# Rotary tables on GpSimd instead of VectorE, two transfers reordered, and one signal for each compression weight

**Trace summary.** The page is one execution under the profiler, slowest core; times in us unless marked ns, Lnnn a source line. Parts: engine busy times, 40 slices in busy tenths (PEclk is TensorE's granted clock), DMA queues, the critical chain, the costliest instruction groups (busy, mean ns, idle before and its releaser), DMA issues.

```text
span 1086.6 us, 14126 instructions; the slowest of 8 cores (1079.1 to 1086.6 us)
## 1 busy us (share of the span) xinstructions
PE 1048.4 (96%) x5314; PEld 871.1 (80%) x5314; DVE 810.3 (75%) x1169; ACT 499.6 (46%) x762; POOL 101.0 (9%) x94
## 2 busy tenths in 40 slices
PE   5799999999999999999999999999999999998997
PEld 5688788888888888887788888788999866777886
DVE  4799958878877887478889687760044899898996
ACT  4454433233233323334344555322004888778774
POOL 0100000000000000000000213265100034300000
PEclk8899999999999999999999999999999999999999
DMA  8820556657557563496645763132135851189990
GB/s 252 289 88 1 191 196 202 214 195 251 204 184 249 198 220 118 156 303 209 223 155 165 222 188 103 54 119 68 36 117 194 277 226 40 41 280 337 348 331 20
DMA packets 64163, 197.39 MB, mean 182 GB/s; under 512 B 6624, under 2 KB 7776, under 8 KB 57056
## 3 DMA queue, kind: packets, MB, share of 16 engines
q1 hardware_dynamic: 64096, 196.49, 54.5%
HBM read 173.14 MB, written 21.23 MB: 179 GB/s over the span
## 4 chain that ended last, share of the span: by engine, by line
PE 78%; DVE 11%; DMA 5%; issue 2%; ACT 2%; SPq 2%; POOL 0%; POOLq 0%; DVEq 0%; ACTq 0%
PE ps L2359 11%; PE ps L2361 10%; PE ps L2360 10%; PE ps L2464 4%; PE ps L2466 4%; PE ps L2465 4%; PE ps L2582 4%; PE ps L2584 4%; PE ps L2583 4%; PE ps L2316 2%; PE ps L2318 2%; PE ps L2317 2%; PE ps L2523 2%; PE ps L2524 2%; PE ps L2525 2%
## 5 line engine op out<-in xcount | busy, mean ns | idle before, releaser
L2359 PE MATMUL ps<-r_main,r_z 128*128 128x512 f32 x616 | 241.8, 393 | 8.0 <-DVE r_main L1576 7.1
L2361 PE MATMUL ps<-r_main,r_z 128*128 128x512 f32 x616 | 240.9, 391 | 0.0
L2360 PE MATMUL ps<-r_main,r_z 128*128 128x512 f32 x616 | 240.7, 391 | 0.0
L882 ACT CAST r_z<-f_main 128x512 fp32r<-128x512 f32 x127 | 77.8, 620 | 173.1 <-PE ps L2361 137.1
L2359 PEld LDWEIGHTS ps<-r_main,r_z 128*128 128x128 f32 x616 | 116.4, 189 | 34.9 <-DVE r_main L1576 8.3
L2360 PEld LDWEIGHTS ps<-r_main,r_z 128*128 128x128 f32 x616 | 116.5, 189 | 24.1
L2361 PEld LDWEIGHTS ps<-r_main,r_z 128*128 128x128 f32 x616 | 116.2, 189 | 24.3
L2023 DVE TENSOR_TENSOR tile_float32r<-tile_float,tile_float32r 128x1024 fp32r<-128x1024 f32 x106 | 123.8, 1218 | 15.8 <-ACT tile_float32r L1162 15.6
L2464 PE MATMUL ps<-r_main 128*128 128x512 f32 x308 | 120.5, 391 | 2.2 <-DVE r_main L1825 1.4
L2466 PE MATMUL ps<-r_main 128*128 128x512 f32 x308 | 119.9, 389 | 0.0
L2465 PE MATMUL ps<-r_main 128*128 128x512 f32 x308 | 119.9, 389 | 0.0
(11 more groups left out here) (289 smaller groups left out, 1797.2 us busy)
## 6 DMA issues: line engine op xcount, KB each, us to landing
tile_float<-in_w_tail SPq DMA_DIRECT2D x53, 1024.0 KB, 11.3
f_main<-in_ada SPq DMA_DIRECT2D x56, 512.0 KB, 8.9
act_d<-f_main SPq DMA_DIRECT2D x77, 256.0 KB, 3.0
f_main<-act_d SPq DMA_DIRECT2D x35, 512.0 KB, 5.8
f_main<-in_wg SPq DMA_DIRECT2D x10, 1024.0 KB, 7.6
f_main<-in_wu SPq DMA_DIRECT2D x10, 1024.0 KB, 7.4
f_w<-in_wo SPq DMA_DIRECT2D x20, 512.0 KB, 4.7
f_r<-in_ada SPq DMA_DIRECT2D x16, 512.0 KB, 15.1
```

The costliest lines, as they stand in the source:

```text
L2359: pe.matmul(out, wh, hi, start=start, stop=False, skip_group_check=True)
L2360: pe.matmul(out, wh, lo, start=False, stop=False, skip_group_check=True)
L2361: return pe.matmul(out, wl, hi, start=False, stop=stop, skip_group_check=True)
```

**Timings so far.**

- median of 3 runs: 1089.16 us (1089.11 to 1224.94)
- profiled execution: 1088.38 us, span 1086.6 us on the slowest core (1079.1 to 1086.6 us)
- TensorE busy: 1048.4 us, 96% of the span
- VectorE busy: 810.3 us, 75%
- ScalarE busy: 499.6 us, 46%
- GpSimd busy: 101.0 us, 9%
- mean granted TensorE clock, slowest core: 0.990
- first matmul of the down product: 467.89 us
- the two compression weights, 1024 KB each: median 8.1 us from issue to landing
- positions, 512 KB: 14.6 us from issue to landing

**Task.**

```python
for l in range(DEPTH):                       # DEPTH = 1, D_MODEL = SEQ = 1024, D_FF = 2816
    h = modulate(rms_norm(x, g_ffn1[l]), sh1, sc1)
    x = x + 0.5 * ga1[:, None, :] * swiglu(h, w_gate1[l], w_up1[l], w_down1[l])
    h = modulate(rms_norm(x, g_mix[l]), sh2, sc2)
    y = hybrid_mixer(h, positions, ...)      # NSA heads, with rotary positions and compressed keys and values; FoX heads
    x = x + ga2[:, None, :] * y
    h = modulate(rms_norm(x, g_ffn2[l]), sh3, sc3)
    x = x + 0.5 * ga3[:, None, :] * swiglu(h, w_gate2[l], w_up2[l], w_down2[l])
return rms_norm(x, g_final)

def partial_rope(x, positions):
    half = ROPE_DIM // 2
    inv_freq = ROPE_THETA ** (-jnp.arange(half, dtype=jnp.float32) / half)
    ang = positions.astype(jnp.float32)[..., None] * inv_freq
    cos = jnp.cos(ang)[:, :, None, :]
    sin = jnp.sin(ang)[:, :, None, :]
    ...

def compress_blocks(kv, pe, w1, w2):
    ...
    return jax.nn.gelu(flat @ w1) @ w2       # w1: 2048 x 128, one for keys and one for values
```

**Change tried.** Three parts. The rotary tables are computed by GpSimd in one block, which begins once TensorE is done with group 16 of the down product (in the third of its seven products), with the same 23 operations; ScalarE takes the sines behind groups 26 and 27 instead of 24 and 25, and VectorE signs one table at group 29 instead of 28. In the DMA queue the loads of groups 5 and 6 now stand ahead of the positions, the stores of the last activation sums and the first four reloads of x. And the two compression weights signal on a semaphore each, where before both had to be there for the first of the two products.

```diff
--- before.py
+++ after.py
@@ -103,6 +103,7 @@
 X_AGAIN_BY = (7, 19, 31)
 D_SUM_OPS = {7: 1, 6: 2, 3: 1}
 D_SUM_AT = [sum(D_SUM_OPS.get(j, 0) for j, _, _ in D_GROUPS[:g + 1]) for g in range(D_N)]
+ROPE_FROM = 16
 D_E = (16, 17, 26, 27, 0, 1, 2, 3, 4, 5, 6)
 D_QUAD = {1: 1, 2: 3, 3: 2}
 D_SUM = (7, 5, 6, 4)
@@ -540,7 +541,7 @@
 
         p_ = {n: sem(f"p_{n}") for n in (
             "own_spilled", "k_in", "k_hi", "k_lo", "k_mm", "k_turned", "k_copied", "turn", "v_in", "v_hi", "v_lo", "v_fox_mm", "v_mm", "v_copied", "v_taken",
-            "own_moved", "tail_used", "w_high", "w_low", "w1_in", "pair", "blocks", "hid_mm", "hid", "cmp_mm", "cmp_out", "own_taken", "q_mm", "q_turned", "q_copied", "q_low", "q_pool", "q_high", "scaled", "st_high", "st_low",
+            "own_moved", "tail_used", "w_high", "w_low", "w1_in0", "w1_in1", "pair", "blocks", "hid_mm", "hid", "cmp_mm", "cmp_out", "own_taken", "q_mm", "q_turned", "q_copied", "q_low", "q_pool", "q_high", "scaled", "st_high", "st_low",
             "zeroed", "fl", "fl_exp", "f_mm", "cf", "mask", "fox_rows", "own_in",
             "scores", "max", "exp", "tr", "ev_act", "ev_dve", "pv", "sum", "o_act", "o_dve", "inv", "o_moved", "o_joined", "merge", "m_mm", "m_act", "m_dve",
             "y_act", "y_dve", "y_mm", "x2", "sq", "sq_mm", "std", "rstd", "h3u", "h3_hi", "h3", "silu", "act", "a_mm", "a_act", "a_dve", "x3", "final")}
@@ -689,9 +690,8 @@
                 act_store(last, 1)
                 down_load(4)
                 down_even(5)
-                sp.dma_start(part_f.bitcast(I32), aps["pos"].partition_broadcast(P)).then_inc(q_["pos"], 16)
-                sum_stores(last)
                 down_load(5)
+                down_load(6)
 
             def x_again(n, h, landed):
                 sp.dma_start(x[:, n, halves(h)], aps["xT"][n][:, halves(h)]).then_inc(landed, 16)
@@ -702,7 +702,9 @@
                 sp.wait_ge(nsem["hl"], 4 * len(X_ORDER))
                 for n in range(4):
                     x_again(n, 1, s["xin"])
-                for g in range(6, D_N):
+                sp.dma_start(part_f.bitcast(I32), aps["pos"].partition_broadcast(P)).then_inc(q_["pos"], 16)
+                sum_stores(PAIRS - 1)
+                for g in range(7, D_N):
                     down_load(g)
                     if 8 <= g < 12:
                         if g == 10:
@@ -804,7 +806,7 @@
 
             sp.wait_ge(p_["v_mm"], NT)
             for kv in range(2):
-                sp.dma_start(w1[kv], aps["w1"][kv]).then_inc(p_["w1_in"], 16)
+                sp.dma_start(w1[kv], aps["w1"][kv]).then_inc(p_[f"w1_in{kv}"], 16)
 
             sp.wait_ge(p_["blocks"], 5)
             sp.wait_ge(p_["k_copied"], 2)
@@ -1003,9 +1005,9 @@
 
                 for g in range(3, D_N):
                     down_high(g)
-                    if g in (24, 25):
-                        table = (rope_s, rope_c)[g == 25]
-                        act.wait_ge(q_["rope"], 1 + (g == 25))
+                    if g in (26, 27):
+                        table = (rope_s, rope_c)[g == 27]
+                        act.wait_ge(q_["rope"], 1 + (g == 27))
                         act.activation(table, table, ACT.Sin).then_inc(q_["sin"], 1)
                     if g == 27:
                         key_weight_high(0)
@@ -1416,6 +1418,32 @@
                     pool.wait_ge(p_["k_hi"], 2 * e + k + 1)
                     pool.tensor_tensor(k_lo[e % K_SLOTS][k], k_raw[:, halves(k)], k_hi[e % K_SLOTS][k].bitcast(F32), ALU.subtract).then_inc(p_["k_lo"], 1)
 
+            def rope_tables():
+
+                steps = [0]
+
+                def own(ins):
+                    steps[0] += 1
+                    ins.then_inc(q_["own"], 1)
+                    pool.wait_ge(q_["own"], steps[0])
+                pool.wait_ge(q_["pos"], 16 * 6)
+                for q in range(1, 4):
+                    pool.wait_ge(both["st"][q], 16 * PAIRS)
+                pool.wait_ge(both["dn"], DOWN_DONE[ROPE_FROM])
+                own(pool.tensor_copy(ang, part_f.bitcast(I32)))
+                own(pool.tensor_scalar(ang, ang, rope_k[:, 0:1], 1.0, ALU.mult, ALU.mult))
+                for k in range(2):
+                    r = (rope_s, rope_c)[k]
+                    own(pool.tensor_scalar(turns, ang, 0.15915494309189535, (0.0, 0.25)[k], ALU.mult, ALU.add))
+                    own(pool.tensor_scalar(turns, turns, 1.0, ROUND, ALU.mult, ALU.add))
+                    own(pool.tensor_scalar(turns, turns, 1.0, -ROUND, ALU.mult, ALU.add))
+                    for n in range(3):
+                        own(pool.tensor_scalar(part_f, turns, -TWO_PI_PARTS[n], 1.0, ALU.mult, ALU.mult))
+                        own(pool.tensor_tensor(r, ang if n == 0 else r, part_f, ALU.add))
+                    if k == 1:
+                        own(pool.tensor_scalar(r, r, 1.0, 1.5707963267948966, ALU.mult, ALU.add))
+                    pool.tensor_scalar(r, r, 3.1415925, -3.1415925, ALU.min, ALU.max).then_inc(q_["rope"], 1)
+
             def squares_added(i):
 
                 pool.wait_ge(nsem["sq"], NT + i + 1)
@@ -1436,6 +1464,7 @@
 
             for i in range(1, 4):
                 squares_added(i)
+            rope_tables()
             down()
 
             def value_weight_low(k):
@@ -1855,43 +1884,9 @@
                     dve.wait_ge(s["x"], 4 * before + m + 1)
                 dve.scalar_tensor_tensor(xs, ps_at(D_BANKS[j][m]), gate[:, n:n + 1], xs, ALU.mult, ALU.add).then_inc(s["x"], 1)
 
-            def rope_tables():
-
-                steps = [0]
-
-                def own(ins):
-                    steps[0] += 1
-                    ins.then_inc(q_["own"], 1)
-                    dve.wait_ge(q_["own"], steps[0])
-                dve.wait_ge(q_["pos"], 16 * 6)
-                own(dve.tensor_copy(ang, part_f.bitcast(I32)))
-                yield
-                own(dve.tensor_scalar(ang, ang, rope_k[:, 0:1], 1.0, ALU.mult, ALU.mult))
-                yield
-                for k in range(2):
-                    r = (rope_s, rope_c)[k]
-                    own(dve.tensor_scalar(turns, ang, 0.15915494309189535, (0.0, 0.25)[k], ALU.mult, ALU.add))
-                    yield
-                    own(dve.tensor_scalar(turns, turns, 1.0, ROUND, ALU.mult, ALU.add))
-                    yield
-                    own(dve.tensor_scalar(turns, turns, 1.0, -ROUND, ALU.mult, ALU.add))
-                    yield
-                    for n in range(3):
-                        own(dve.tensor_scalar(part_f, turns, -TWO_PI_PARTS[n], 1.0, ALU.mult, ALU.mult))
-                        yield
-                        own(dve.tensor_tensor(r, ang if n == 0 else r, part_f, ALU.add))
-                        yield
-                    if k == 1:
-                        own(dve.tensor_scalar(r, r, 1.0, 1.5707963267948966, ALU.mult, ALU.add))
-                        yield
-                    dve.tensor_scalar(r, r, 3.1415925, -3.1415925, ALU.min, ALU.max).then_inc(q_["rope"], 1)
-                    yield
-
             def down():
 
                 s, gate = both, mods_half[:, GA1, :]
-                tables = rope_tables()
-                steps = {4: 2, 5: 2, **{i: 1 for i in range(6, 13)}, 18: 2, 20: 2, 21: 3, 22: 3, 23: 2}
                 for g in range(3, D_N):
                     if g in X_AGAIN_BY:
                         landed, count = {7: (s["xin"], 64), 19: (s_x_top, 144), 31: (s_x[0], 80)}[g]
@@ -1907,17 +1902,11 @@
                     if g + 1 < D_N:
                         down_sums(g + 1)
                     down_low(g)
-                    if g == 4:
-
-                        for q in range(1, 4):
-                            dve.wait_ge(s["st"][q], 16 * PAIRS)
-                    for _ in range(steps.get(g, 0)):
-                        next(tables, None)
                     if g == 28:
-
+                        shift_scale(1)
+                    if g == 29:
                         dve.wait_ge(q_["sin"], 2)
                         dve.tensor_scalar(rope_s, rope_s, rope_k[:, 1:2], 1.0, ALU.mult, ALU.mult).then_inc(q_["rope"], 1)
-                        shift_scale(1)
                     if g == 35:
                         scaled_low(1, -1)
                     if 36 <= g < 40:
@@ -2533,9 +2522,8 @@
             def hidden_products(kv):
 
                 pe.wait_ge(p_["blocks"], 5 * (kv + 1))
+                pe.wait_ge(p_[f"w1_in{kv}"], 16)
                 if kv == 0:
-
-                    pe.wait_ge(p_["w1_in"], 32)
                     pe.wait_ge(p_["k_copied"], 2 * len(K_PLAIN))
                 for j in range(16):
                     mm = pe.matmul(ps_hid[kv], w1[kv][:, j, :], blk_m[:, j, :], start=j == 0, stop=j == 15)
```

**Outcome.** The edit hardly moved the run time (+0.34%).

The changed kernel took 1092.77 us (median of 7 runs) against 1089.16 us: slower by 0.34%, ratio 1.0034, 95% interval 1.0024 to 1.0045. One execution of each kernel had some cores at a lower granted clock (1231.43 and 1224.94 us), and the ratio leaves these two out. The forecast was 1086.0 us, faster. The profile after is of an execution of 1092.77 us, span 1091.0 us on its slowest core, core 1 (1086.9 to 1091.0 us).

A forecast was written before the change was run, and what follows sets the result against it. The prediction took TensorE to bound the kernel. Gains of 1 to 2 us and 1.5 to 1.9 us, with the GpSimd work fitting, made 1089.2 minus about 3 us: 1086.0 us, range 1081.5 to 1090.5 us.

The forecast's parts named there:

- TensorE is the bound, and most of VectorE's work in the down product is hidden: Down product, 576 to 596 us: TensorE busy all 20.00 us, VectorE 18.98 us, so only TensorE's losses can be won.
- Gain of 1 to 2 us early in the down product: Early down product: moving eleven rotary steps off VectorE and loading activations earlier gives TensorE back 1 to 2 us.
- Gain of 1.5 to 1.9 us at the compression products: Before the first compression product, idle 1.94 us: its weight should land by about 806 us, giving 1.5 to 1.9 us.
- The cost of the move to GpSimd: Down product: GpSimd needs 40 us from near 555 us, tables done near 595 us, fitting with 12 us to spare.
- The strongest way to the other side: GpSimd and VectorE slow each other; GpSimd needs 65 us, ScalarE held to 620 us, TensorE idle 13 us: 1102 us.

**Why the prediction was wrong.**

The main cause of the measured outcome: GpSimd's table operations and VectorE's subtractions slow each other (a subtraction of 1.22 us took 2.06 or 3.41 us), and VectorE had no room for it, so that TensorE stood still for 4.9 to 7.4 us on every core near 590 us. With the tables on GpSimd as the only difference the kernel took 1096.05 us against 1090.04 us (ratio 1.0071); with the tables left on VectorE and the rest of the change in, 1085.42 us (ratio 0.9963; some of the table steps stood later there than before, and the sines where they had been). The two ratios multiply to 1.0034, which is the ratio of the whole change (1089.16 to 1092.77 us), though each is known only to about 0.2%. With the second table's computation left out, nearly half of GpSimd's work, the changed kernel took 1087.11 us (ratio 0.9978), and the wait fell to between 0.7 and 2.2 us. With all of GpSimd's work begun ten groups earlier and let go in pairs it took 1095.14 us (ratio 1.0055).

The profiles of single cores show how gains and loss add up. Core 0, the slowest before, won 2.2 us early in the down product and 1.9 us at the compression products, waited 4.9 us for the addition, and its span went from 1086.6 to 1088.7 us. Core 1 had only 1.2 and 0.2 us to win and waited 7.4 us; its span went from 1081.1 to 1091.0 us, and it became the slowest.

- **TensorE is the bound, and most of VectorE's work in the down product is hidden: right.** In the kernel before TensorE was busy 20.00 of 20 us from 576 to 596 us. That is also why the delay counted at once: VectorE stood at 18.98 us of 20 there.
- **Gain of 1 to 2 us early in the down product, by lighter VectorE work and earlier loads: right.** From 468 to 555 us TensorE of core 1 went from 85.81 us busy to all 87.00 us, with VectorE going from 70.78 to 62.13 us; over the cores TensorE was busy 84.15 to 86.64 us before (mean 85.5) and 87.00 us on all after, a gain of 1.5 us in the mean. By the same window of one profile each, both halves of the step had a share: the mean was 86.4 us with the tables moved alone, and 86.0 us with the loads reordered and the tables left on VectorE.
- **Gain of 1.5 to 1.9 us at the compression products, by one signal for each weight: shown on some cores, not sized in time.** The idle 1.94 us of core 0 is gone, but only cores 0, 3, 4 and 7 had 1.2 to 2.0 us there before; core 1 had 0.2 us and cores 2, 5 and 6 had none. With the signals split as the only difference the runs scattered over some 20 us and gave no ratio. With the loads reordered, the signals split and the tables left on VectorE the ratio was 0.9963, about 4.0 us, where the forecast had 3 for both gains; how the 4.0 us divide was not measured.
- **The cost of the move to GpSimd: the step that failed.** The forecast costed GpSimd against one deadline, ScalarE's sines, and found 12 us to spare. That held roughly: GpSimd needed 46.6 us instead of 40 us and was done at 601.6 us instead of 595 us, and TensorE never stood still for a table. But in the sum VectorE was taken as a lane that only gets lighter: its slowing stood there at nothing. In fact, on core 1, it lost ten table steps of 8.5 us between 564 and 583 us, gained 15.7 us of slower subtractions and sums, and was 7 us late with adding the fourth product into x. TensorE waited 7.39 us there (4.9 us and more on the others) for the PSUM bank's result to be taken. The low clock behind the wait cost another 1.7 us.
- **The strongest way to the other side: the right pair of engines, the wrong victim.** The forecast named GpSimd and VectorE slowing each other as the way to a slower kernel, but let only GpSimd be late (65 us instead of 40 us), through ScalarE, with 13 us of idle TensorE and so 1102 us; its own gain of 3 us was left out of that sum. GpSimd needed 46.6 us. The slowed side that mattered was VectorE, through the addition into x.
- **Late transfers, which the forecast did not name: a consequence.** VectorE waited 1.48 and 1.10 us for activations at 580.02 and 585.63 us on core 1. The chain of waits of the changed kernel's core 1 shows why for the second (start us, us, what):

```profile
575.21 3.34 DVE r_main L1854
578.57 0.37 SPq L634
578.98 6.56 DMA f_main<-act_d
```

  The load is issued once the late subtraction of 3.34 us has freed its slot. With the old order of loads and the tables on GpSimd the long wait for the addition stayed, 7.4 us on core 1, and so did VectorE's waits for activations, 1.38 and 1.55 us. So the order was not the cause.

How the two engines meet can be read from the durations on core 1 after. Beside a GpSimd TENSOR_SCALAR the subtraction took 2.06 us, beside a GpSimd TENSOR_TENSOR 3.41 us, alone 1.22 us; GpSimd's TENSOR_SCALAR took 1.90 us beside subtractions and 1.05 us while VectorE did the additions that read PSUM (at 557.33 us, inside the additions that begin at 555.60 us). Four such additions took 2.71 us beside GpSimd's tensor operations and 2.73 us in the kernel before without GpSimd. So what the trace ties to the slowing is not the overlap in time but the operands: two inputs in SBUF against one there and one from PSUM. One subtraction and one TENSOR_SCALAR together take 1.98 us (the starts at 561.37 and 563.35 us), nearer the sum of both alone (2.27 us) than the longer of the two (1.22 us). The Trainium skill, page "SBUF — State Buffer", section "Who interferes with whom", says it as a rule: "A DVE instruction with two SBUF inputs contends with a GpSimd instruction that reads SBUF", and one with a single SBUF input outside VectorE's two-port modes does not. The trace agrees with both halves, with the numbers above. The Trainium skill, same page, section "SBUF: two separate sides", says that whichever of the two starts first keeps the shared ports for its whole instruction while the other fully blocks; the added 2.19 us beside a GpSimd TENSOR_TENSOR whose shortest was 2.38 us is close to that.

The price could have been read before. In the kernel before, core 1, GpSimd's two subtractions and VectorE's, by timeline:

```profile
596.80 3.57 POOL L1417 TENSOR_TENSOR tile_float32r<-f_main,tile_float32r 128x512 fp32r<-128x512 f32 x2 [565.61 <-ACT tile_float32r L1044]
```

```profile
599.13 2.32 DVE L1823 TENSOR_TENSOR r_main<-f_w,r_main 128x1024 fp32r<-128x1024 f32 x1
601.38 1.21 DVE L1825 TENSOR_TENSOR r_main<-f_main,r_main 128x1024 fp32r<-128x1024 f32 x1
```

The subtraction takes 2.32 us while GpSimd runs, and 1.21 us right behind it.

**What to carry to other kernels.**

Before work is moved from VectorE to GpSimd, look in the trace for instructions of VectorE that run while GpSimd runs, and compare their duration with the same line elsewhere. Where VectorE's work has two inputs in SBUF, cost the move as if both queues were one for the operations that meet. The time saved on VectorE is what its steps took there (8.5 us). The time added is most of the length of each GpSimd operation that meets such an instruction: 0.84 us for one of 1.05 us, 2.19 us for one of 2.38 us, 15.7 us in all here. As an estimate, GpSimd's 23 operations at these shortest durations are 32 us, so about half of them were paid by VectorE. And read VectorE's busy share with its count of instructions: from 555 to 600 us on core 1 it went from 45 instructions in 40.56 us to 28 in 41.82 us, and busy time alone looks as if nothing had been taken away.

**What was not expected of the hardware.**

- A slowed instruction counts as busy for its whole length: VectorE of core 1 was busy 20.00 of 20 us from 556 to 576 us with 16 instructions, where it had been busy 18.93 us with 22.
- Who is held varies. With the tables begun ten groups earlier, GpSimd's first cast took 6.92 us, while VectorE's subtractions beside it kept 1.22 us. In the changed kernel, where no subtraction ran beside it, it took 1.04 us. The long one ended 0.9 us behind the start of VectorE's first gap in a while, of 0.38 us, and this time the subtraction behind the gap was held (1.60 us). In the changed kernel GpSimd's operations waited for one subtraction at most (1.90 us instead of 1.05 us). What decides which of the two is held was not settled:

```profile
505.71 6.92 POOL L1435 CAST f_z<-f_z 128x1024 f32<-128x1024 int32 x1 [471.77 <-PE ps L2457]
```

```profile
508.77 1.23 DVE L1854 TENSOR_TENSOR r_main<-f_w,r_main 128x1024 fp32r<-128x1024 f32 x1
...
511.04 0.69 DVE L1868 TENSOR_TENSOR f_w<-f_e 128x512 f32<-128x512 f32 x1
512.12 1.60 DVE L1854 TENSOR_TENSOR r_main<-f_w,r_main 128x1024 fp32r<-128x1024 f32 x1 [0.38 <-ACT r_main L936]
```

- A wait of TensorE can cost more than its length: behind 7.39 us the matmuls ran for about 3.5 us at the lower level (0.43 us apart, granted clock 0.50, 1.2 GHz), 1.7 us lost. Behind 2.17 us, in the kernel with nearly half of GpSimd's work left out, they fell to the same spacing too, after three matmuls at full pace. Behind the 1.11 us of the kernel before the granted clock stayed at 1.00 (496 to 516 us).
